# Value products at the end of every tick, and the outputs of the longer groups one tick later

## The chip, the cores and the metric

The kernel runs on one core of one Trainium2 chip. The metric is the time of one execution on the device in microseconds (us), lower is better. It is given as the median of several executions; a separate execution is recorded by the hardware profiler.

## What is computed

One decoder layer on x of 1024 tokens by 1024 features, in float32. The input is RMS-normalised and projected to queries, keys and values of three groups of heads (64 features each) and to a gate. Cut to what matters:

```
stick-breaking, 8 heads:  a[t,s] = sigmoid(z[t,s]) * prod_{s<j<t} (1 - sigmoid(z[t,j])),  s < t;   out = a @ v
forgetting,     8 heads:  p = softmax(z + L[t] - L[s]),  s <= t;                                   out = p @ v
memory,         4 heads:  p = softmax(z) over 256 memory tokens;                                   out = p @ v
y   = per-head RMSnorm(concat(out)) * silu(gate)
out = RMSnorm(x + y @ w_out)
```

z are scaled scores q.k. The first two kinds are causal: the 128 queries of block i see only keys of blocks 0 to i.

## The kernel before

Each value is split into an upper and a lower part of lower precision (`_hi` by ScalarE, `_lo` by VectorE or GpSimd), and a product is two or three matmuls of such parts. Every engine has its own instruction queue, written out by hand, and the queues meet by semaphores.

The attention runs in ten phases of 16 ticks: two for the memory heads ("mm"), then, for each of four pairs of heads, one for forgetting heads ("fx") and one for stick-breaking heads ("sb"). Tick i makes the scores of unit i: 128 queries of one head against all its keys. Four units are a group (512 queries of one head). Groups alternate between c = 1, the second half of the sequence with 8 key blocks ("longer"), and c = 0, with 4 key blocks ("shorter"). Eight more ticks (160 to 167) drain the pipeline. In each tick TensorE issues, in this order (lines 1161 to 1182): the scores of unit i (two matmuls for each chunk, L1056 and L1057, into two banks in turn); about half of the tick's share of projection work, a stream of steps of three matmuls (L904 to L906, or L949 for the output projection in the last phase), shared out by `PARTS`; from tick 38 on, the value products; the transposes of finished weights (L1070, four 128x128 blocks for a step, two banks in turn); the rest of the projection steps. Up to tick 37 the value products come behind all of this instead (`late`).

A step is one block of 128 keys of a group. It goes through these stations, each on another engine:

- TensorE, tick t: `transposes` puts the weights of the group's 512 queries turned into a T bank. It waits for the `lower_part` of the step two before.
- ScalarE, `upper_part` (L1295): copies the T bank rounded to pT, which has three places. It waits (L1294) until the value product of the step three before is done.
- VectorE, `lower_part` (L1905): writes the rest to pT.
- TensorE, tick t + 1: `values` (L1089 and L1090) adds v times pT to O_BANK, a single bank.

A longer group has two steps in each of four ticks, a shorter one two steps in every second tick. With 8m the first tick of a longer group, its own steps are transposed in ticks 8m+5 to 8m+8 and multiplied by v in 8m+6 to 8m+9; the shorter group behind it is transposed in 8m+9 and 8m+11 and multiplied in 8m+10 and 8m+12. So the last value products of a longer group stand in a tick 8(m+1)+1, and the first of the shorter group in 8(m+1)+2. Ticks of that kind, 8m+2, are 42, 50, 58 and so on to 162. No step is transposed in them.

When a group is done, `output_lo` (ScalarE, L1309) copies half of O_BANK to o_tmp, and `output` (VectorE, L1914) adds the other half into yT and counts `o_read`. `OUT_AT` says in which tick: 4g + 9 for group g. The first value product of the next group overwrites O_BANK and waits for `o_read` (L1086).

VectorE's queue in a tick (lines 2082 to 2135), as far as it matters: in fx phases `logits` of unit i (L1885, L1894); the evacuation of projection pieces that were finished in the tick before (`READ`: L1739 for V, L1772 and L1773 for K, L1764 for Q, L1776 for the gate); `output`; `lower_part` of the steps transposed in this tick; in sb phases `stick` of unit i, a scan (L1865) and a product (L1871). ScalarE's queue in a tick (lines 1481 to 1536): in sb phases the evacuations and the sigmoids of unit i (L1271, L1272), in fx phases the exponentials of unit i - 1 (L1288) and the evacuations; `output_lo`; `upper_part`.

The DMA queue of SyncE and GpSimd's queue are the same in both kernels, line by line; they see the moved instructions only through the semaphores.

Of the kernel before, what the change touches and what calls it, by code (L numbers as in the profile page):

```python
# [36 lines left out]
UNITS = 16  # L37
N_UNITS = UNITS * N_PH
N_GROUPS = N_UNITS // 4
# [13 lines left out]
def make_unit(u):  # L53
    ph, group = u // UNITS, u // 4
    kind, it = PHASES[ph]
    h, c = GROUP_OF[group % 4]
    j = u % 4
    tb = 4 * c + j
    if kind == "mm":
        row = (0 if group % 2 == 0 else 3328) + j * MEM  # L60
    else:
        row = (0 if c else 3328) + sum((4 * c + i + 1) * P for i in range(j))
    return Unit(ph, kind, it, h, c, j, tb, MEM if kind == "mm" else (tb + 1) * P, group, row)


UNIT = [make_unit(u) for u in range(N_UNITS)]
# [34 lines left out]
def t_tick(k):  # L101
    t = STEP[k]
    x = UNIT[4 * t.group]
    if x.kind == "mm":
        return 4 * t.group + 5
    return 4 * t.group + 5 + (t.s // 2 if x.c else t.s // 2 * 2)
# [1 line left out]

T_AT = [[k for k in range(len(STEP)) if t_tick(k) == i] for i in range(N_TICKS)]
PV_AT = [[k for k in range(len(STEP)) if t_tick(k) + 1 == i] for i in range(N_TICKS)]  # L110
OUT_AT = {4 * g + 9: g for g in range(N_GROUPS)}

# [211 lines left out]
def small_of(what, c, of):  # L326
    return next(n for n, p in enumerate(SMALL) if (p.what, p.c, p.of) == (what, c, of))
# [36 lines left out]
def hybrid_layer(nc, x, mem, w_tiles, w_forget, w_out, norm_w, mem_norm_w, out_norm_w, b_forget,  # L364
# [9 lines left out]
    with ExitStack() as ctx:  # L374
# [45 lines left out]
        def v_of(region):  # L420

            return region[:, 6 * S:8 * S].rearrange("p (b x c) -> p b x c", b=NB, x=4)
# [7 lines left out]
        def region_of(ph):  # L430
            return sb_heads if PHASES[ph][0] == "sb" else fx_heads
# [459 lines left out]
        def _(pe):  # L891
# [121 lines left out]
            def small(n):  # L1013
                p = SMALL[n]
                if n and p.what in ("MT", "NT"):
                    pe.wait_ge(small_done, n)
                o = banks[:, SMALL_BANK, :]
                if p.what == "MT":
                    pe.wait_ge(piece_done, piece_of("memV", p.c, None) + 1)
                    for b in range(MB):  # L1020
                        mm = pe.transpose(o[:, b * P:(b + 1) * P], mem_v_raw[p.c][:, b * P:(b + 1) * P], ident[:, :])
                elif p.what == "NT":
                    pe.wait_ge(totals_in, NT_BEFORE[n] + 1)
                    mm = pe.transpose(o[:, 0:P], totals[:, :, :].rearrange("p i f -> p (i f)"), ident[:, :])
                else:

                    return
                mm.then_inc(small_ready, 1)
# [13 lines left out]
            def scores(u):  # L1042
                t = UNIT[u]
                if u % UNITS == 0:
                    pe.wait_ge(k_dup, 64 if t.kind == "mm" else 64 + 32 * (t.ph - 1))
                    pe.wait_ge(piece_done, piece_of("memQ" if t.kind == "mm" else "Q", 1, t.ph) + 1)
                q0 = slice(t.tb * P, (t.tb + 1) * P)
                if t.kind == "mm":
                    q, k = mem_q[:, 2 * t.it + t.h, q0], mem_k[:, 2 * t.it + t.h, :, :]
                else:  # L1050
                    q, k = q_of(region_of(t.ph))[:, t.h, q0], k_of(region_of(t.ph))[:, t.h, :, :]
                for i, (c0, c1) in enumerate(spans(t.width, t.kind)):
                    g = CHUNK0[u] + i
                    read_wait(g)
                    o = banks[:, S_BANK + g % 2, 0:c1 - c0]
                    pe.matmul(o, q, k[:, 0, c0:c1], start=True, stop=False)  # L1056
                    pe.matmul(o, q, k[:, 1, c0:c1], start=False, stop=True).then_inc(s_ready, 1)  # L1057

            def transposes(n):
                t = STEP[n]  # L1060
                u = 4 * t.group
                if t.first:
                    if UNIT[u].kind == "sb":
                        pe.wait_ge(sb_p, sb_no(u + 4))
                    else:
                        pe.wait_ge(fx_p, fx_no(u + 4))
                if n >= 2:
                    pe.wait_ge(t_lo, n - 1)
                for j in range(t.j0, 4):
                    mm = pe.transpose(banks[:, T_BANK + n % 2, j * P:(j + 1) * P], p_row(u + j)[:, t.s * P:(t.s + 1) * P],  # L1070
                                      ident[:, :])
                mm.then_inc(t_ready, 1)

            def values(n):
                t = STEP[n]
                x0 = UNIT[4 * t.group]
                if x0.kind == "mm":
                    v = mem_v[:, t.s, x0.it, 2 * x0.h:2 * x0.h + 2, :].rearrange("p x c -> p (x c)")
                else:
                    v = v_of(region_of(x0.ph))[:, t.s, 2 * x0.h:2 * x0.h + 2, :].rearrange("p x c -> p (x c)")  # L1080
                if t.first and n == 0:
                    pe.wait_ge(small_done, small_of("MT", 1, None) + 1)
                if t.first and t.group % 4 == 0 and x0.kind != "mm":
                    pe.wait_ge(v_done, 2 * (x0.ph - 1))
                if t.first and t.group:
                    pe.wait_ge(o_read, t.group)  # L1086
                pe.wait_ge(t_lo, n + 1)
                cols = slice(t.j0 * P, CW)
                pe.matmul(banks[:, O_BANK, cols], v, pT[:, n % 3, 0, cols], start=t.first, stop=t.last, skip_group_check=True)  # L1089
                pe.matmul(banks[:, O_BANK, cols], v, pT[:, n % 3, 1, cols], start=False, stop=t.last,  # L1090
                          skip_group_check=True).then_inc(pv_done, 1)

            def end_outputs(n):

                m, b, first = M_ORDER[n], END_BANK[n], END_FROM[n]
                if n == 0:
                    pe.wait_ge(wo_ready[LAST - 1], 32)
                    pe.wait_ge(wo_ready[LAST], 32)
                    pe.wait_ge(sb_read, chunks_of("sb", len(CHUNK_UNIT)))
                    pe.wait_ge(ye_lo, 3)  # L1100
                elif n == 1:
                    pe.wait_ge(t_lo, len(STEP))
                else:
                    pe.wait_ge(res_sum, n - 1)
                if n == 4:
                    pe.wait_ge(ye_lo, 4)
                for e in range(first, N_PH):
                    for l, r in ((0, 0), (0, 1), (1, 0)):
                        for c in range(2):
                            mm = pe.matmul(banks[:, b + c, :], y_end[e - LAST + 1][:, l, m * P:(m + 1) * P], wo_part(e, r)[:, c, :],  # L1110
                                           start=(e == first and (l, r) == (0, 0)), stop=(e == LAST and l == 1))
                mm.then_inc(proj_out, 1)
# [48 lines left out]
            for i in range(N_TICKS):  # L1161
                if i < N_UNITS:
                    scores(i)
                for _ in range(PARTS[i] - PARTS[i] // 2):
                    next(work_left)

                late = i < 2 * UNITS + 6
                if not late:
                    for n in PV_AT[i]:
                        values(n)  # L1170

                for n in T_AT[i]:
                    transposes(n)
                for n in SMALL_AT[i]:
                    small(n)
                for _ in range(PARTS[i] // 2):
                    next(work_left)
                if late:
                    for n in PV_AT[i]:
                        values(n)  # L1180
                if i in END_AT:
                    end_outputs(END_AT[i])
            for n in (2, 3):
# [11 lines left out]
        def _(act):  # L1195
# [41 lines left out]
            def split_next(q):  # L1237
                if closes_tile(PIECE[q]) and w_follows(PIECE[q].tile):
                    act.wait_ge(piece_ready, q + 1)
                    split_hi(w_follows(PIECE[q].tile))  # L1240
# [240 lines left out]
            for i in range(N_TICKS):  # L1481
# [13 lines left out]
                for j, (_, split) in enumerate(W_OUT_AT):  # L1495
                    if i == split:
                        w_out_hi(j)
# [3 lines left out]
                for q in READ[i]:  # L1501
# [6 lines left out]
                    if not weights_first:  # L1508
                        split_next(q)
                if i in OUT_AT:  # L1510
                    output_lo(OUT_AT[i])
                for n in T_AT[i]:
# [180 lines left out]
        def _(dve):  # L1693
# [388 lines left out]
            for i in range(N_TICKS):  # L2082
# [24 lines left out]
                for n in ended:  # L2107
                    finish_small(n)
                if i in OUT_AT:
                    output(OUT_AT[i])  # L2110
                early = [n for n in SMALL_AT[i] if SMALL[n].what == "N1" and SMALL[n].of < LAST]
# [87 lines left out]
```

## Time and profile before

| | before |
|---|---|
| time, median of 3 runs (lowest to highest) | 783.72 us (783.58 to 783.74) |
| profiled execution, its own time | 784.63 us |
| its span, first to last instruction | 781.8 us |
| TensorE matmuls busy | 770.8 us, 99% of the span |
| VectorE busy | 609.5 us, 78% |
| ScalarE busy | 445.7 us, 57% |
| GpSimd busy | 262.6 us, 34% |
| TensorE clock granted | 1.0 of full speed |

The profiler's span lies inside the execution's time; the 2.8 us between them are start and end. Matmuls are pipelined: a matmul of 512 columns is shown with 0.39 us, and the next one starts 0.23 us after it. In the rows below, "0.26 <-DVE peak L1885" in brackets means that the engine was idle for 0.26 us ahead of this instruction and that the named one released it. PE is TensorE, DVE VectorE, ACT ScalarE, POOL GpSimd.

### The profile page before, as it was taken

What the parts mean: (1) busy time and instruction counts of PE and PEld (TensorE: products, weight loads), DVE (VectorE), ACT (ScalarE), POOL (GpSimd) and SP (SyncE); (2) the same over time, 40 slices, a digit from 0 to 9 for tenths busy, and PEclk for the clock granted to TensorE, in tenths of its full rate; (3) what the DMA queues carried; (4) which work ended last, traced back from release to release, by engine and by line L of the source; (5) the groups of instructions that cost most, each with busy time, mean ns of one, the idle gap of its engine ahead of it and who ended that gap; (6) DMA issues with size and microseconds to landing.
All of it is one profiled execution on the core that took longest, in us unless ns stands there. A gap on an engine that the chain in (4) does not pass through costs nothing.

```text
span 781.8 us, 11859 instructions
## 1 busy us (share of the span) xinstructions
PE 770.8 (99%) x3966; PEld 646.5 (83%) x3966; DVE 609.5 (78%) x1206; ACT 445.7 (57%) x920; POOL 262.6 (34%) x440
## 2 busy tenths in 40 slices
PE   8999999999999999999999999999999999999997
PEld 8878888888888888888888888888888888888885
DVE  6886687766789977778997877899777679885776
ACT  7767764556656555675646566565555474642233
POOL 0112724252247326223832431384225133310000
PEclk9999999999999999999999999999999999999999
DMA  9413864234125424522361443235233498235323
GB/s 346 148 49 139 274 207 123 68 82 135 68 68 143 141 55 109 135 68 68 100 176 50 122 96 107 68 95 130 93 89 85 109 370 304 95 133 178 131 101 141
DMA packets 79948, 101.64 MB, mean 130 GB/s; under 512 B 39048, under 2 KB 55432, under 8 KB 78864
## 3 DMA queue, kind: packets, MB, share of 16 engines
q1 hardware_dynamic: 79888, 100.89, 41.8%
q8 instruction: 31, 0.51, 0.3%
q14 instruction: 29, 0.24, 0.1%
HBM read 66.11 MB, written 25.85 MB: 118 GB/s over the span
## 4 chain that ended last, share of the span: by engine, by line
PE 86%; DVE 6%; DMA 2%; ACT 2%; issue 2%; POOL 1%; SPq 0%; DVEq 0%; ACTq 0%; POOLq 0%
PE banks L904 15%; PE banks L906 15%; PE banks L905 15%; PE banks L949 11%; PE banks L1070 8%; PE banks L1090 4%; PE banks L1056 4%; PE banks L1057 4%; PE banks L1089 4%; PE banks L1110 2%; PE banks L1141 1%; DMA hT<-wo_dram 1%; DVE sb_heads L1764 1%; DVE pT L1905 1%; DMA yT<-in_mem 1%
## 5 line engine op out<-in xcount | busy, mean ns | idle before, releaser
L904 PE MATMUL banks<-hT,w_parts 128*128 128x512 f32 x576 | 237.5, 412 | 0.3 <-DVE sb_heads L1764 0.2
L906 PE MATMUL banks<-hT,w_parts 128*128 128x512 f32 x576 | 225.8, 392 | 0.0
L905 PE MATMUL banks<-hT,w_parts 128*128 128x512 f32 x576 | 225.3, 391 | 0.0
L1295 ACT ACTIVATE pT<-banks 128x512 fp32r<-128x512 f32 x208 | 92.5, 498 | 120.1 <-PE banks L1070 119.8
L1905 DVE TENSOR_TENSOR pT<-banks,pT 128x512 fp32r<-128x512 f32 x208 | 108.2, 562 | 56.9 <-ACT pT L1295 55.7
L906 PEld LDWEIGHTS banks<-hT,w_parts 128*128 128x128 f32 x576 | 108.1, 188 | 24.5
L904 PEld LDWEIGHTS banks<-hT,w_parts 128*128 128x128 f32 x576 | 108.5, 188 | 16.5 <-DVE sb_heads L1764 1.0
L905 PEld LDWEIGHTS banks<-hT,w_parts 128*128 128x128 f32 x576 | 108.9, 189 | 13.5
L1563 POOL TENSOR_TENSOR w_parts<-w_raw,w_parts 128x1024 fp32r<-128x1024 f32 x34 | 82.0, 2412 | 90.4 <-ACT w_parts L1198 90.4
L1570 POOL TENSOR_SCALAR_AFFINE_SELECT work<-work 128x128 f32<-128x128 f32 x64 | 35.8, 559 | 182.2 <-ACT work L1272 182.2
L1865 DVE TENSOR_TENSOR_SCAN work<-work 128x639 f32<-128x639 f32 (+3 forms) x64 | 90.7, 1417 | 3.6 <-POOL work L1570 3.5
L1271 ACT ACTIVATE work<-banks 128x512 f32<-128x512 f32 (+2 forms) x96 | 47.5, 495 | 70.8 <-PE banks L1057 52.6
L1070 PE MATMUL banks<-ident,work 128*128 128x128 f32 x640 | 87.1, 273 | 0.0
L1070 PEld LDWEIGHTS banks<-ident,work 128*128 128x128 f32 x640 | 74.8, 140 | 10.1
L949 PE MATMUL banks<-hT,fx_heads 128*128 128x512 f32 x288 | 73.6, 394 | 0.3 <-DMA hT<-wo_dram 0.3
L949 PEld LDWEIGHTS banks<-hT,fx_heads 128*128 128x128 f32 x288 | 52.7, 188 | 10.9 <-DMA hT<-wo_dram 0.7
L1288 ACT ACTIVATE work<-work,npeak 128x640 f32<-128x640 f32 (+3 forms) x64 | 49.7, 776 | 19.0 <-DVE npeak L1894 18.7
L1871 DVE TENSOR_TENSOR work<-work 128x639 f32<-128x639 f32 (+3 forms) x64 | 52.5, 821 | 6.6
L1885 DVE CUSTOM_DVE_ANT_0 work<-banks,negL 128x512 f32<-128x512 f32 (+3 forms) x56 | 32.1, 573 | 22.0 <-PE banks L1057 20.7
L1272 ACT ACTIVATE work<-banks 128x512 f32<-128x512 f32 (+2 forms) x96 | 47.7, 497 | 0.0
L1581 POOL TENSOR_SCALAR_AFFINE_SELECT diag<-negL 128x128 f32<-128x128 f32 x64 | 20.1, 317 | 71.5 <-DVE npeak L1894 71.5
L1056 PE MATMUL banks<-sb_heads 128*128 128x256 f32 (+2 forms) x128 | 41.5, 325 | 0.1
(254 smaller groups left out, 1345.2 us busy)
## 6 DMA issues: line engine op xcount, KB each, us to landing
w_raw<-in_w_tiles SPq DMA_DIRECT2D x36, 512.0 KB, 3.7
hT<-wo_dram SPq DMA_DIRECT2D x14, 512.0 KB, 7.8
fx_heads<-fx_heads SPq DMA_DIRECT2D x8, 512.0 KB, 6.7
negL<-negL_dram SPq DMA_DIRECT2D x8, 512.0 KB, 5.4
yT_dram<-silu SPq DMA_DIRECT2D x8, 512.0 KB, 4.0
sb_heads<-sb_heads SPq DMA_DIRECT2D x8, 512.0 KB, 7.2
negL<-yT_dram SPq DMA_DIRECT2D x8, 512.0 KB, 4.5
work<-in_x SPq DMA_DIRECT2D x6, 512.0 KB, 7.4
```

The costliest lines, as they stand in the source:

```text
L904: pe.matmul(o, w[0][:, k, :], hT[:, 0, k, tok], start=(k == 0), stop=False)
L905: pe.matmul(o, w[0][:, k, :], hT[:, 1, k, tok], start=False, stop=False)
L906: mm = pe.matmul(o, w[1][:, k, :], hT[:, 0, k, tok], start=False, stop=(k == KT - 1))
L949: mm = pe.matmul(banks[:, bank_of(q + c - p.c), :], yt, wo_part(j, r)[:, c, :], start=(fresh and j == order[0] and (l, r) == (0, 0)), stop ...
L1056: pe.matmul(o, q, k[:, 0, c0:c1], start=True, stop=False)
L1070: mm = pe.transpose(banks[:, T_BANK + n % 2, j * P:(j + 1) * P], p_row(u + j)[:, t.s * P:(t.s + 1) * P], ident[:, :])
L1288: act.activation(p_row(u), p_row(u), ACT.Exp, bias=top, accum_out=total).then_inc(fx_p, 1)
L1295: act.activation(pT[:, n % 3, 0, cols], banks[:, T_BANK + n % 2, cols], ACT.Copy).then_inc(t_hi, 1)
L1563: pool.tensor_tensor(w_part(n, 1), by_tiles(w_raw_of(n)), w_part(n, 0).bitcast(F32), ALU.subtract).then_inc(w_lo, 1)
L1865: dve.tensor_tensor_scan(left, left, left, 1.0, ALU.mult, ALU.bypass).then_inc(scanned, 1)
L1871: dve.tensor_tensor(b[:, 0:w - 1], b[:, 0:w - 1], f[:, 1:w], ALU.mult).then_inc(sb_p, 1)
L1905: dve.tensor_tensor(pT[:, n % 3, 1, cols], banks[:, T_BANK + n % 2, cols], pT[:, n % 3, 0, cols].bitcast(F32), ALU.subtract).then_inc(t_lo, 1)
```

## The change

Two edits. `values` is called at the end of the tick in all ticks, where it stood there only up to tick 37; from tick 38 on it had stood between the two halves of the projection steps, ahead of the transposes. And `OUT_AT` gives causal groups with c = 1 the tick 4g + 10 instead of 4g + 9; ScalarE's `output_lo` and VectorE's `output` both go by it. Groups with c = 0 and the memory groups keep theirs.

```diff
-OUT_AT = {4 * g + 9: g for g in range(N_GROUPS)}
+OUT_AT = {4 * g + 9 + (1 if UNIT[4 * g].c and UNIT[4 * g].kind != "mm" else 0): g for g in range(N_GROUPS)}
...
                 for _ in range(PARTS[i] - PARTS[i] // 2):
                     next(work_left)
 
-                late = i < 2 * UNITS + 6
-                if not late:
-                    for n in PV_AT[i]:
-                        values(n)
-
                 for n in T_AT[i]:
                     transposes(n)
                 for n in SMALL_AT[i]:
                     small(n)
                 for _ in range(PARTS[i] // 2):
                     next(work_left)
-                if late:
-                    for n in PV_AT[i]:
-                        values(n)
+                for n in PV_AT[i]:
+                    values(n)
                 if i in END_AT:
                     end_outputs(END_AT[i])
```

## Rows read from the trace of the kernel before

**Rows 1.** The page: busy time with its share of the span; TensorE's clock in 40 slices.
```profile
PE 770.8 (99%) x3966; PEld 646.5 (83%) x3966; DVE 609.5 (78%) x1206; ACT 445.7 (57%) x920; POOL 262.6 (34%) x440
...
PEclk9999999999999999999999999999999999999999
```

**Rows 2.** Waits of TensorE: us in total, times, longest.
```profile
PE banks L1089 <- DVE pT L1905: 0.9, 2, 0.6
```

**Rows 3.** Timeline (start us, us, instruction) of TensorE, ticks 66 and 67.
```profile
285.99 0.39 PE L1056 MATMUL banks<-fx_heads 128*128 128x512 f32 x1
...
287.48 0.39 PE L1089 MATMUL banks<-pT,sb_heads 128*128 128x512 f32 x1
...
288.28 0.40 PE L904 MATMUL banks<-hT,w_parts 128*128 128x512 f32 x1
...
288.98 0.39 PE L1056 MATMUL banks<-fx_heads 128*128 128x512 f32 x1
```

**Rows 4.** Timeline of VectorE, ticks 65 and 66.
```profile
284.63 0.69 DVE L1914 TENSOR_TENSOR yT<-banks,o_tmp 64x512 f32<-64x512 f32 x1 [0.79 <-ACT o_tmp L1309]
285.36 1.16 DVE L1905 TENSOR_TENSOR pT<-banks,pT 128x512 fp32r<-128x512 f32 x2
286.78 0.69 DVE L1885 CUSTOM_DVE_ANT_0 work<-banks,negL 128x512 f32<-128x512 f32 x1 [0.27 <-PE banks L1057]
...
288.50 0.71 DVE L1739 STREAM_TRANSPOSE work<-banks 128x512 f32<-128x512 f32 x1
```

**Rows 5.** Timeline of ScalarE, tick 65.
```profile
284.50 0.96 ACT L1295 ACTIVATE pT<-banks 128x512 fp32r<-128x512 f32 x2
```

**Rows 6.** Timeline of VectorE and of TensorE, end of tick 74.
```profile
318.07 0.69 DVE L1773 TENSOR_TENSOR sb_heads<-banks,sb_heads 64x512 fp32r<-64x512 f32 x1
...
318.23 0.39 PE L1056 MATMUL banks<-fx_heads 128*128 128x512 f32 x1
```

**Rows 7.** Timeline of TensorE, start of ticks 138 and 139.
```profile
601.24 0.39 PE L1056 MATMUL banks<-fx_heads 128*128 128x512 f32 x1
...
604.92 0.39 PE L1056 MATMUL banks<-fx_heads 128*128 128x512 f32 x1
```

**Rows 8.** Timeline of TensorE, start of ticks 90 and 91.
```profile
388.43 0.39 PE L1056 MATMUL banks<-sb_heads 128*128 128x512 f32 x1
...
393.46 0.39 PE L1056 MATMUL banks<-sb_heads 128*128 128x512 f32 x1
```

**Rows 9.** Timeline of TensorE, start of ticks 82 and 83.
```profile
347.40 0.39 PE L1056 MATMUL banks<-sb_heads 128*128 128x512 f32 x1
...
353.25 0.39 PE L1056 MATMUL banks<-sb_heads 128*128 128x512 f32 x1
```

**Rows 10.** Timeline of VectorE, then of TensorE, ticks 145 to 147.
```profile
636.27 1.16 DVE L1905 TENSOR_TENSOR pT<-banks,pT 128x512 fp32r<-128x512 f32 x2
...
639.19 1.04 DVE L1871 TENSOR_TENSOR work<-work 128x767 f32<-128x767 f32 x1
640.15 0.67 DVE L1776 SCALAR_TENSOR_TENSOR w_raw<-w_raw,banks 128x512 f32<-128x512 f32 x1
...
637.11 0.47 PE L1089 MATMUL banks<-pT,fx_heads 128*128 128x512 f32 x1 [0.62 <-DVE pT L1905]
...
638.80 0.40 PE L1056 MATMUL banks<-sb_heads 128*128 128x512 f32 x1
```

**Rows 11.** Timeline of TensorE: start of tick 65, and a projection step in tick 91.
```profile
281.21 0.50 PE L1056 MATMUL banks<-fx_heads 128*128 128x512 f32 x1 [0.26 <-DVE peak L1885]
...
397.10 0.49 PE L1070 MATMUL banks<-ident,work 128*128 128x128 f32 x3
397.50 0.50 PE L904 MATMUL banks<-hT,w_parts 128*128 128x512 f32 x1
```

**Rows 12.** Groups of TensorE by line: count, busy us, mean ns, idle before.
```profile
L1141 PE MATMUL banks<-ident,work 128*128 128x128 f32 x48 | 7.2, 272 | 0.0
L1147 PE MATMUL banks<-ident 128*128 128x128 f32 x36 | 6.5, 365 | 1.7 <-POOL ident L1651 1.7
```

## Prediction

> **What bounds the kernel now.** I read the page first. TensorE is busy for 770.8 of 781.8 us, at a granted clock that is full in every slice [rows 1]; its 11 us without work hold both ends of the kernel too. Then the waits of TensorE: the value products (L1089) waited 0.9 us in all for VectorE [rows 2]. So the kernel is bound by the rate at which TensorE goes through its queue. What removes neither TensorE work nor a TensorE wait gives nothing, and a wait that a new order puts into that queue is paid in full, because nothing behind it was late. The change adds and removes no instruction. It reorders, so the question is which wait comes last at each moved place. For that I read the timeline tick by tick, TensorE beside VectorE. A tick starts with its first score product (L1056).
>
> **Part 1, value products to the tick's end.** Up to tick 37 they stood there already, so only ticks 38 to 162 change. The work itself is the same wherever it stands: 0.80 us for the pair of steps of tick 66 (287.48 to 288.28) [rows 3].
>
> What comes free later is a buffer. pT has three places, and `upper_part` of the second step transposed in a tick waits (L1294) for the first value step of the same tick. That one stood ahead of the transposes and now ends the tick. In tick 65 VectorE did both `lower_part`s from 285.36 to 286.52 [rows 4]. Now the second waits: tick 65 ends at 285.99 [rows 3]; the last value step, 128 columns, takes a seventh of 0.80 us, and a 512-column matmul's row lasts 0.39 us, so the first value step is done at about 286.1. Half of ScalarE's 0.96 us for two [rows 5], 0.07 us between engines and VectorE's 0.55 us (the shorter of its two) follow: the second `lower_part` ends at 287.19, that is 1.20 us after the next tick's start. I use this 1.20 below. The transposes that need it come in the tick behind that, after score products and a projection step.
>
> Alone this costs between 0 (VectorE has room) and 0.7 us a tick (287.19 less 286.52, where VectorE already ends last). The latter holds at the turns from a stick-breaking to a softmax phase: TensorE stood for VectorE at 281.21 [rows 11]. I take 0.6 us at two such turns, 0.3 at the third (its tick has one projection step more) and, as an estimate, 0.1 at each of two opposite turns: +1.7 us. Against it, in ticks 59, 91 and 123 a projection step had a wait of its own: three transposes take 0.33 us, but the step came 0.40 us behind them and took 0.50 us instead of 0.39 [rows 11]. The new wait of part 2, one tick ahead of it, covers that: about 0.2 each, -0.7 with rounding upward. Sum +1.0 us.
>
> **Part 2, the output of a longer group a tick later.** Sixteen times 0.69 us of VectorE (L1914), behind ScalarE's L1309, go from tick 8m+1 to 8m+2. Nothing is added. But O_BANK is one bank: `values` of the first step of the shorter group behind it waits for `o_read` (L1086), and that step is due in the same tick 8m+2, now at its end. Behind it in TensorE's queue stand the next scores and all the rest. Before, the output of tick 65 ended at 285.32 [rows 4] and the product began at 287.48 [rows 3]: 2.2 us of room. Now VectorE must first get through tick 8m+2.
>
> Ticks 66 and 98, softmax with a `V` piece to evacuate. `logits` and transpose ran from 286.78 to 289.21, 2.43 us [rows 4]; they now start at 287.12 and end at 289.55. Output 0.72, 0.07 to TensorE: 290.34. TensorE is ready at 288.98 less 0.80 = 288.18 [rows 3]. Wait 2.16 us, plus 0.1 for the restart (a matmul behind a wait lasts 0.50 instead of 0.39 us [rows 11]): 2.26.
>
> Ticks 74 and 106, with a `K` piece: VectorE is through with it at 318.76, so hand-over at 319.55 against 318.23 less 0.80 [rows 6]: 2.12, with the restart 2.22. These four: **9.0 us**.
>
> Softmax ticks 42, 130 and 138 without a piece: tick 138 starts at 601.24, `lower_part` ends at 602.44, `logits` 1.74 us later at 604.18 (from L1885 to L1739 in tick 66 [rows 4]), hand-over 604.97, against 604.92 less 0.80 [rows 7]. With the restart 0.95, three times: **2.9 us**.
>
> Stick-breaking ticks 58, 90 and 122: the output goes behind scan and product of the unit before, which end 2.80 us after the second `lower_part` (637.43 to 640.23 in tick 145 [rows 10]). Tick 90 starts at 388.43: 389.63, then 392.43, hand-over 393.22, against 393.46 less 0.80 [rows 8]. With the restart 0.66, three times: **2.0 us**.
>
> Ticks 50, 82 and 114 are longer: 347.40 gives 348.60, 351.40, hand-over 352.19, against 353.25 less 0.80 = 352.45 [rows 9]. Room 0.26: **0**, at worst 0.5 each.
>
> Tick 146: VectorE is late already, and TensorE stood 0.62 us for its `lower_part` until 637.11. That wait goes. But the `lower_part`s end at 636.70 (0.73 earlier, the output is gone from ahead of them), scan and product at 639.50, the gate piece (L1776) at 640.09, hand-over 640.88; with 0.80 of value products and 0.1 of restart the next tick starts at 641.78 instead of 638.80 [rows 10]: **3.0 us**, net of the wait that goes. Ticks 154 and 162 lie in kind between tick 90 and tick 138; I take 0.75 each: **1.5 us**.
>
> Sum: 9.0 + 2.9 + 2.0 + 3.0 + 1.5 + 1.0 = 19.4 us on the profiled execution's 784.63: 804.0. The runs shown have their median 0.9 us lower, at 783.72: **803.1**.
>
> **Rivals.**
> (a) Not slower: the moved outputs end in time. Then only gains are left, tick 146's wait (0.9 with what follows it) and the 0.7 of ticks 59, 91 and 123: 783.7 - 1.6 = 782.1. It decides where VectorE reaches L1914 in tick 66: by 287.4 instead of 289.6. For it: ticks 50, 82 and 114 have room. Against: the code puts `logits` and the piece, 2.43 us, ahead of the output, and VectorE stood for tick 66's score products until 286.78 [rows 4].
> (b) Only half: set free by one wait, ScalarE and VectorE run ahead, and the later ones shrink. If all but the first of each phase halve, some 9 us go: 794. Against: each wait is counted from score products that TensorE issues behind the previous wait.
> (c) More: the late `lower_part`s also hold up transposes. Twelve waits of 0.4 us: 808.
> (d) The clock. It is full throughout [rows 1], and in the causal part no idle time was as long as the 3 us forecast for tick 146. At the start 36 small matmuls took 6.5 us, 365 ns each; later ones 272 [rows 12]. A stretch like it at 1.2 GHz behind tick 146 costs half of 6.5: 803.1 + 3 = 806.
> By the Trainium skill (TensorE: Matmul & The Clock Gate, Why this matters for your kernels) gaps between bursts of matmuls are what lowers the clock in the middle of a kernel; by it (d) would deserve more. The rows show the clock full after every gap so far.
>
> **How the numbers follow.** Forecast 0.77, (a) 0.07, (b) 0.06, (c) 0.08, (d) 0.02. The range, 796 to 809, leaves out (a), (b) and tails. Below, the small waits (ticks 42, 58, 90, 122, 130, 138, 154, 162) come out at nothing: -6.4. Above stand (c) and half a microsecond more. About 0.2% is what a measurement of this kernel tells from no change. Faster by more 0.04, within 0.03 (both from (a)), slower 0.93.
>
> **What would show it.** TensorE waits at L1089 for DVE L1914, some 13 times, 16 to 18 us in all, four near 2.2 and one near 3; full clock; unchanged matmul time. If L1914 ends before the product is due in tick 66, I am wrong altogether. Waits at L1070 for DVE L1905 speak for (c), and waits that shrink within a phase for (b).

## The result, and the profile after

| | before | after |
|---|---|---|
| time, median | 783.67 us (783.58 to 783.74) | 810.33 us (809.98 to 812.93) |
| ratio after / before | | 1.0344, 95% interval 1.0329 to 1.0359 |
| profiled execution, its own time | 784.63 us | 810.17 us |
| its span | 781.8 us | 808.4 us |

The change makes the kernel 3.4% slower. The forecast was 803.1 us with a range of 796 to 809, so the direction and the main mechanism were right, and the size was 7.2 us too small, just outside the range.

The page of the kernel after, against [rows 1]. TensorE executes the same 3966 matmuls, yet is busy 8.6 us longer, and 29 us of the span are without work instead of 11:

```profile
PE 779.4 (96%) x3966; PEld 647.1 (80%) x3966; DVE 610.7 (76%) x1206; ACT 451.3 (56%) x920; POOL 264.1 (33%) x440
...
PEclk9999999999999999999999999999999999999999
```

The other engines' busy times moved by 6 us at most, so nothing else got more work. The row of clocks looks as it did before, and hides something (below).

The waits of TensorE (who was waited for: us in total, times, longest), against [rows 2]:

```profile
PE banks L1089 <- DVE yT L1908: 13.9, 12, 3.4
PE banks L904 <- DVE fx_heads L1767: 2.6, 3, 0.9
PE banks L1056 <- DVE peak L1879: 2.3, 5, 0.7
```

The first row is the wait that the prediction is about: the value product stands for the output (L1908 here, L1914 before; behind the edit VectorE's and ScalarE's lines are 6 lower). The second was not foreseen: a projection step waits for VectorE's evacuation of a K piece (L1767, before L1773). Nothing of the kind is in the kernel before.

Tick 66, TensorE and then VectorE, against [rows 3] and [rows 4] (start us, us, instruction, idle before and who ended it):

```profile
289.65 0.44 PE L1056 MATMUL banks<-fx_heads 128*128 128x512 f32 x1
...
291.67 0.40 PE L906 MATMUL banks<-hT,w_parts 128*128 128x512 f32 x1
293.95 0.50 PE L1089 MATMUL banks<-pT,sb_heads 128*128 128x512 f32 x1 [1.88 <-DVE yT L1908]
...
294.86 0.39 PE L1056 MATMUL banks<-fx_heads 128*128 128x512 f32 x1
```

```profile
288.36 0.69 DVE L1899 TENSOR_TENSOR pT<-banks,pT 128x512 fp32r<-128x512 f32 x1 [0.84 <-ACT pT L1289]
290.27 0.56 DVE L1899 TENSOR_TENSOR pT<-banks,pT 128x384 fp32r<-128x384 f32 x1 [1.21 <-ACT pT L1289]
290.74 0.68 DVE L1879 CUSTOM_DVE_ANT_0 work<-banks,negL 128x512 f32<-128x512 f32 x1
...
292.46 0.71 DVE L1733 STREAM_TRANSPOSE work<-banks 128x512 f32<-128x512 f32 x1
293.20 0.69 DVE L1908 TENSOR_TENSOR yT<-banks,o_tmp 64x512 f32<-64x512 f32 x1
```

This is the chain that was forecast, link by link. The second `lower_part` ends at 290.83, that is 1.18 us after the tick's start (forecast 1.20). `logits`, then the V piece, then the output, which ends at 293.89, 0.06 us before the value product. The tick lasts 294.86 - 289.65 = 5.21 us instead of 2.99: +2.2 (forecast 2.26).

The missed wait, in tick 88. TensorE and then VectorE, after:

```profile
390.74 0.40 PE L906 MATMUL banks<-hT,w_parts 128*128 128x512 f32 x1
391.99 0.50 PE L904 MATMUL banks<-hT,w_parts 128*128 128x512 f32 x1 [0.85 <-DVE fx_heads L1767]
...
392.78 0.40 PE L1089 MATMUL banks<-pT,sb_heads 128*128 128x512 f32 x1
```

```profile
391.24 0.69 DVE L1767 TENSOR_TENSOR fx_heads<-banks,fx_heads 64x512 fp32r<-64x512 f32 x1
```

And the same place in the kernel before:

```profile
380.51 0.34 PE L1090 MATMUL banks<-pT,sb_heads 128*128 128x384 f32 x1
380.69 0.49 PE L1070 MATMUL banks<-ident,work 128*128 128x128 f32 x3
...
381.48 0.40 PE L906 MATMUL banks<-hT,w_parts 128*128 128x512 f32 x1
381.72 0.40 PE L904 MATMUL banks<-hT,w_parts 128*128 128x512 f32 x1
```

```profile
380.81 0.69 DVE L1773 TENSOR_TENSOR fx_heads<-banks,fx_heads 64x512 fp32r<-64x512 f32 x1
```

A step that starts a Q projection needs the bank that the K evacuation frees. Before, it came at 381.72 and the evacuation had ended at 381.50: 0.22 us of room, behind 0.8 us of value products. After, those products stand behind the step, not ahead of it. The evacuation itself is later too: it ends 4.64 us after its tick's start (387.29), where it ended 4.27 us after it (377.23) before.

Last, the clock, read in stretches (stretch, its length, busy time of PE, PEld, DVE, ACT and POOL with instructions, granted clock, DMA). The kernel after, around the ends of ticks 74 and 98, and in tick 146:

```profile
323.00:326.70 3.70, 1.76 (x9) 1.19 (x8) 2.25 (x6) 3.31 (x6) 2.53 (x2) 1.00 0.00 0
326.80:330.10 3.30, 3.30 (x9) 2.52 (x9) 1.84 (x7) 0.00 (x0) 1.54 (x2) 0.50 0.78 231
330.20:334.00 3.80, 3.80 (x23) 3.23 (x21) 1.08 (x5) 3.21 (x8) 0.29 (x1) 1.00 0.97 209
439.00:442.70 3.70, 1.82 (x8) 1.17 (x7) 3.05 (x10) 2.05 (x5) 0.29 (x1) 1.00 0.09 16
442.90:446.10 3.20, 3.20 (x10) 2.63 (x9) 1.30 (x4) 0.00 (x0) 0.00 (x0) 0.50 0.36 61
446.30:450.00 3.70, 3.70 (x20) 3.05 (x19) 1.70 (x9) 2.56 (x6) 0.29 (x1) 1.00 0.00 0
661.00:664.00 3.00, 0.93 (x5) 0.84 (x6) 2.86 (x7) 0.00 (x0) 0.00 (x0) 1.00 1.11 362
```

Shortly behind the waits of ticks 74 and 98 TensorE ran at 0.50 of its clock, 1.2 instead of 2.4 GHz: 9 and 10 matmuls, where the stretches of 3.8 and 3.7 us behind hold 23 and 20. The 40 slices of the page are 20 us long, and 3.4 us at half speed leave a slice at 0.92, which it prints as 9. The clock is not the same in every execution: three of the four of the changed kernel took 809.98 to 810.48 us at a mean granted clock of 0.992 to 0.994, the fourth 812.93 us at 0.990. The kernel before had 0.998 to 1.000.

Where the 26.6 us of span went, tick by tick (each tick's length is the distance of its first score product from the next tick's; after less before):

| where | forecast | measured |
|---|---|---|
| waits for the output in ticks 8m + 2 | 18.4 | 18.0 |
| Q step behind the K evacuation, ticks 56, 88, 120 | none | 3.5 (1.15, 1.13, 1.18) |
| clock at half behind ticks 74 and 98 | none (rival d: 3, behind tick 146) | 3.2 |
| turns of phases, ticks 48, 64, 80, 96, 112, 128 | 1.7 | 2.1 |
| shorter ticks 59, 91, 123 | -0.7 | -0.4 |
| sum | 19.4 | 26.4 |

(The expectations below count the first row with 17.3 us, without the whole of ticks 154 and 162.)

### The profile page after: what moved, and what is told of

It reads as the page before. It is cut to its first block, busy times and chain, and to the rows that moved or that the text cites. A ratio compares the mean times of both kernels' runs of the same rounds, so it can differ in the third digit from the quotient of the medians.

```text
span 808.4 us, 11859 instructions
## 1 busy us (share of the span) xinstructions
PE 779.4 (96%) x3966; PEld 647.1 (80%) x3966; DVE 610.7 (76%) x1206; ACT 451.3 (56%) x920; POOL 264.1 (33%) x440
## 4 chain that ended last, share of the span: by engine, by line
PE 78%; DVE 13%; ACT 4%; issue 3%; DMA 1%; SPq 0%; DVEq 0%; ACTq 0%
PE banks L904 13%; PE banks L906 13%; PE banks L905 13%; PE banks L949 10%; PE banks L1070 8%; PE banks L1089 4%; PE banks L1056 4%; PE banks L1090 4%; PE banks L1057 4%; DVE work L1859 3%; PE banks L1110 2%; DVE work L1879 2%; DVE work L1865 1%; DVE pT L1899 1%; DVE yT L1908 1%
## 5 line engine op out<-in xcount | busy, mean ns | idle before, releaser
L1289 ACT ACTIVATE pT<-banks 128x512 fp32r<-128x512 f32 x208 | 99.6, 501 | 186.5 <-PE banks L1070 104.4
L1899 DVE TENSOR_TENSOR pT<-banks,pT 128x512 fp32r<-128x512 f32 x208 | 112.7, 564 | 95.2 <-ACT pT L1289 93.7
L904 PEld LDWEIGHTS banks<-hT,w_parts 128*128 128x128 f32 x576 | 108.9, 189 | 21.2 <-DVE fx_heads L1767 3.9
L1557 POOL TENSOR_TENSOR w_parts<-w_raw,w_parts 128x1024 fp32r<-128x1024 f32 x34 | 83.9, 2468 | 92.5 <-ACT w_parts L1192 92.5
L1859 DVE TENSOR_TENSOR_SCAN work<-work 128x639 f32<-128x639 f32 (+3 forms) x64 | 95.3, 1489 | 0.2
L1564 POOL TENSOR_SCALAR_AFFINE_SELECT work<-work 128x128 f32<-128x128 f32 x64 | 32.9, 514 | 189.3 <-ACT work L1266 189.3
L1070 PEld LDWEIGHTS banks<-ident,work 128*128 128x128 f32 x640 | 76.1, 140 | 13.8
L1070 PE MATMUL banks<-ident,work 128*128 128x128 f32 x640 | 86.7, 272 | 0.0
L1865 DVE TENSOR_TENSOR work<-work 128x639 f32<-128x639 f32 (+3 forms) x64 | 54.9, 858 | 6.6
L1879 DVE CUSTOM_DVE_ANT_0 work<-banks,negL 128x512 f32<-128x512 f32 (+3 forms) x56 | 32.1, 573 | 25.2 <-PE banks L1057 23.9
L1089 PE MATMUL banks<-pT,sb_heads 128*128 128x512 f32 (+1 forms) x112 | 39.3, 357 | 5.9 <-DVE yT L1908 5.5
```

The source lines that it names most:

```text
L904: pe.matmul(o, w[0][:, k, :], hT[:, 0, k, tok], start=(k == 0), stop=False)
L1289: act.activation(pT[:, n % 3, 0, cols], banks[:, T_BANK + n % 2, cols], ACT.Copy).then_inc(t_hi, 1)
L1557: pool.tensor_tensor(w_part(n, 1), by_tiles(w_raw_of(n)), w_part(n, 0).bitcast(F32), ALU.subtract).then_inc(w_lo, 1)
L1859: dve.tensor_tensor_scan(left, left, left, 1.0, ALU.mult, ALU.bypass).then_inc(scanned, 1)
L1865: dve.tensor_tensor(b[:, 0:w - 1], b[:, 0:w - 1], f[:, 1:w], ALU.mult).then_inc(sb_p, 1)
L1899: dve.tensor_tensor(pT[:, n % 3, 1, cols], banks[:, T_BANK + n % 2, cols], pT[:, n % 3, 0, cols].bitcast(F32), ALU.subtract).then_inc(t_lo, 1)
```

## The experiments

Theory T is this table. The first four runs take it apart: each edit alone, the output put elsewhere, and the idle time filled. All ratios are to the kernel before.

**1. Value products at the end, outputs as before (v_only).**

```diff
-OUT_AT = {4 * g + 9 + (1 if UNIT[4 * g].c and UNIT[4 * g].kind != "mm" else 0): g for g in range(N_GROUPS)}
+OUT_AT = {4 * g + 9: g for g in range(N_GROUPS)}
```

> Only the first edit: value products at the tick's end in all ticks, outputs of all groups in tick 4g + 9 as before. Theory T: of the 26.6 us that the changed kernel lost, 17.3 are waits of the value products for the moved outputs, 3.2 a clock at half speed, and 6.1 come from the late value products alone. Here no value product waits for an output (before: none; changed kernel: 13.9 us for VectorE L1908), the clock is full, and the wait of the Q projection step for VectorE's K evacuation (L1767, 2.6 us in all) stays. But VectorE's queue now holds an output ahead of the lower_parts in the very tick whose last instructions are the value products it needs: up to 1.8 us late in 16 ticks, of which 0 to 0.7 us each reaches TensorE. 783.7 + 6.1 = 790 at least, 801 at most, 795 taken. Rival R1 (the outputs' tick is what matters little, the value products' place is nearly all of the loss): over 803.

Measured: 798.57 us, ratio 1.0190 (1.0175 to 1.0205), within T's bounds, 3.6 above the value taken. Full clock, and no wait for an output at L1089. VectorE in ticks 65 and 66:

```profile
290.56 0.69 DVE L1908 TENSOR_TENSOR yT<-banks,o_tmp 64x512 f32<-64x512 f32 x1 [2.93 <-ACT o_tmp L1303]
291.28 1.16 DVE L1899 TENSOR_TENSOR pT<-banks,pT 128x512 fp32r<-128x512 f32 x2
```

VectorE stands 2.93 us for an output whose products come last in the tick, with both `lower_part`s queued behind it. What TensorE waits for is then VectorE's work that comes late: reading the scores (L1879), and the evacuations of the gate (L1770) and of a Q projection (L1758):

```profile
PE banks L1056 <- DVE peak L1879: 3.0, 7, 0.7
PE banks L904 <- DVE silu L1770: 2.6, 3, 0.9
PE banks L904 <- DVE fx_heads L1758: 2.5, 3, 0.8
```

So the first edit without the second costs 15 us. What follows for rival R1: it fails, since over 11 us of the loss need the second edit.

**2. Outputs a tick later, value products as before (o_only).**

```diff
-OUT_AT = {4 * g + 9: g for g in range(N_GROUPS)}
+OUT_AT = {4 * g + 9 + (1 if UNIT[4 * g].c and UNIT[4 * g].kind != "mm" else 0): g for g in range(N_GROUPS)}
```

> Only the second edit: outputs of the 16 longer groups a tick later, value products where they were, ahead of the transposes. Theory T: the value product of tick 8m + 2 is asked for about 0.7 us earlier than in the changed kernel (the second half of the projection steps lies between), and VectorE hands over about 0.35 us earlier (no late lower_part). So the 16 waits grow by some 0.35 us each: 17.3 + 5.6 = 23 us, and the clock falls after the longest of them, 1.6 us each, two to five times: 810 to 815, 812 taken. The Q step's wait is gone. Rival R1 (the place of the value products is nearly all of the loss): under 795.

Measured: 818.85 us, 1.0451 (1.0434 to 1.0469). Slower than both edits together, as T has it and R1 excludes, and 4 us above T's bound. Waits of TensorE, and the stretches behind ticks 74 and 106, in tick 146 and behind it:

```profile
PE banks L1089 <- DVE yT L1914: 27.2, 16, 4.3
```

```profile
327.10:330.40 3.30, 3.30 (x10) 2.72 (x9) 0.34 (x1) 0.07 (x1) 1.71 (x3) 0.50 0.60 190
...
477.30:480.50 3.20, 3.20 (x10) 2.61 (x9) 0.19 (x1) 0.09 (x1) 1.74 (x3) 0.50 0.60 172
665.00:668.30 3.30, 0.00 (x0) 0.00 (x0) 3.17 (x4) 0.52 (x2) 1.10 (x2) 1.00 1.11 345
668.40:671.70 3.30, 3.28 (x9) 2.70 (x10) 1.09 (x4) 0.00 (x0) 0.00 (x0) 0.50 1.02 408
```

All 16 value products wait, those of ticks 50, 82 and 114 too (1.6 us each, against 0.1 in the changed kernel), and three times, behind ticks 74, 106 and 146, the clock halves. My 0.35 us for a wait's growth was too small, because the expectation takes the value product as asked for 0.7 us earlier in every tick. That is one projection step, as in the softmax ticks; in ticks 58, 90 and 122 two steps stand between the two places, in ticks 50, 82 and 114 three (2.1 us). These ticks grew by 1.2 and by 1.5 us each. The Q step's wait is gone, so it belongs to the first edit.

**3. The output behind the lower_parts (placed).** Value products at the end; the output of a longer group is back in tick 4g + 9, behind `upper_part` in ScalarE's queue and behind `lower_part` in VectorE's. (In stick-breaking ticks VectorE's `stick` still follows it, so it is not the last thing of the tick, as the expectation has it.) VectorE's part of the edit, cut; ScalarE's is the same around `output_lo` and `upper_part`:

```diff
+                out_late = i in OUT_AT and UNIT[4 * OUT_AT[i]].c and UNIT[4 * OUT_AT[i]].kind != "mm"
-                if i in OUT_AT:
+                if i in OUT_AT and not out_late:
                     output(OUT_AT[i])
...
                 for n in T_AT[i]:
                     lower_part(n)
+                if out_late:
+                    output(OUT_AT[i])
```

> The changed kernel with the outputs of the longer groups back in tick 4g + 9, but as the last thing of that tick in the queues of ScalarE (behind upper_part) and VectorE (behind lower_part). Theory T: no lower_part is held up by an output, and the output is done about 2.0 us after the start of tick 8m + 2, long before its value product. So the 13.9 us of waits for VectorE L1908 go, with them their restarts and both clock falls: 810.3 - 17.3 - 3.2 = 789.8; logits of tick 8m + 2 begin 1.2 us later than before, which may cost up to 0.3 us at 16 ticks: 789 to 795. Rival R2 (the late lower_parts and what they hold up are the larger part of the loss): over 800.

Measured: 792.59 us, 1.0113 (1.0098 to 1.0128), inside T's 789 to 795; rival R2 (over 800) fails. The clock is full and no value product waits for an output:

```profile
PE banks L1056 <- DVE peak L1882: 2.6, 5, 0.7
...
PE banks L904 <- DVE fx_heads L1770: 2.3, 3, 0.8
```

18 us of the loss go when the outputs alone are put elsewhere: the waits and both clock falls, 21.2 us, less some 3 us that other ticks cost more (ticks 51, 59, 83, 91, 115 and 123 0.3 us each, against the kernel before). 9 us stay with the late value products and the outputs at this place.

**4 and 5. The idle time filled (filled, filled2).** The changed kernel with matmuls of ident by ident, whose result nobody reads, ahead of the value products in the ticks with the long waits. The code is that of filled2, cut; in filled, `FILL_AT` names ticks 66, 74, 98 and 106, with 14 calls each; in filled2 it gives 8 calls to these four and 13 to tick 146.

```diff
+                if i in FILL_AT and PV_AT[i]:
+                    pe.wait_ge(t_lo, PV_AT[i][0] + 1)
+                    for _ in range(FILL_AT[i]):
+                        pe.matmul(banks[:, T_BANK + PV_AT[i][0] % 2, 0:P], ident[:, :], ident[:, :], start=True, stop=True)
                 for n in PV_AT[i]:
                     values(n)
```

> The changed kernel with 14 matmuls of 128 columns (ident times ident into the T bank that the value product's step has left, result unused) ahead of the value products in ticks 66, 74, 98 and 106, where TensorE stands idle for 2.2 us. They take about 1.5 us of that idle time and cost nothing by themselves. Theory T (it is the idle gap that lets the clock fall): the granted clock is full throughout, the waits for VectorE L1908 stay apart from these four, and the time is 810.3 - 3.2 = 807.1. Rival R3 (the clock falls for another reason, the gaps are not it): two stretches at half clock stay, 810.3.

Measured: 813.28 us, 1.0378 (1.0362 to 1.0393), neither 807 nor 810. The trace explains it: each call gave two matmuls, 28 in a gap of some 2 us, taking 3.3 us. Ticks 66, 74, 98 and 106 got longer by 0.9 us each for that. In the profiled execution ticks 127 and 149 took 0.6 and 0.8 us more as well, the latter behind a wait of 1.0 us for a transfer; the filling does not explain these two. Both clock falls are gone, but one stands behind tick 146, whose 3.4 us of idle time had no filling and where the clock had held in the changed kernel (last row of its stretches above):

```profile
662.00:665.30 3.30, 0.52 (x2) 0.48 (x3) 3.10 (x6) 0.00 (x0) 0.59 (x2) 1.00 1.08 368
665.50:668.70 3.20, 3.20 (x10) 2.61 (x9) 3.06 (x3) 1.60 (x4) 0.00 (x0) 0.50 1.07 386
```

So the amount was mended:

> The run before this one of the same idea put 28 matmuls of 0.12 us into each gap where 14 were meant, 3.3 us of work into gaps of 2.2, and a fall of the clock came behind tick 146 instead. Here 16 such matmuls (1.9 us) stand in the gaps of ticks 66, 74, 98 and 106 of the changed kernel and 26 (3.0 us) in that of tick 146, each a little shorter than its gap. Theory T (the idle time of TensorE is what lets the clock fall, and a fall costs 1.3 to 1.6 us): full clock throughout, every wait for VectorE's output still paid, 810.3 - 2.9 = 807.4, with 806.5 to 808.5 as bounds. Rival R3 (the falls have another cause): two falls stay, 810.3.

Measured: 806.64 us, 1.0294 (1.0277 to 1.0311), the 807.4 of T within 0.8. R3 (810.3) fails. The clock is full to the last tick, and all four executions ran at a mean granted clock of 0.998 or 0.999; tick 75 is 1.56 us shorter, tick 99 1.28, tick 98 0.25, together 3.1 us, and the ticks with the filling kept their lengths (tick 98 apart). The kernel does 90 matmuls more than the changed one and is 3.7 us faster.

**6 and 7. What holds up the Q step (q88, q87).** Both start from the kernel of experiment 3 and move the value products ahead of the transposes again, in three ticks each: q88 in ticks 56, 88 and 120, q87 in the ticks before them. Theory T2 says that the Q step waits mainly because it is asked for earlier, and in the smaller part because the K evacuation ends later.

```diff
+                late = i not in (56, 88, 120)
+                if not late:
+                    for n in PV_AT[i]:
+                        values(n)
                 for n in T_AT[i]:
                     transposes(n)
...
-                for n in PV_AT[i]:
-                    values(n)
+                if late:
+                    for n in PV_AT[i]:
+                        values(n)
```

> The kernel with the outputs put behind the lower_parts (792.6), and in ticks 56, 88 and 120 alone the value products ahead of the transposes again. Theory T2: the Q projection step there waits mainly because the projection steps are asked for 0.8 us earlier once the value products no longer stand ahead of them (at 3.6 us after the tick's start, where they were asked for at 4.4 us before), and only 0.4 us because VectorE's K evacuation ends later (4.54 instead of 4.27). So the wait falls from about 1.0 to 0.1 us three times: 792.6 - 2.7 = 789.9. Rival R4 (it is the late place in pT, that is the value products of the tick before): no gain, 792.6.

> The counterpart: in ticks 55, 87 and 119 alone, the ticks before, the value products ahead of the transposes again. Theory T2: the second lower_part and all that VectorE does behind it come 0.3 to 0.4 us earlier in ticks 56, 88 and 120, and the Q step's wait shrinks by as much, 0.3 us three times: 792.6 - 1.0 = 791.6. Rival R4: the whole wait goes, 792.6 - 3.0 = 789.6.

Measured: q88 790.18 us, 1.0084 (1.0068 to 1.0100), as T2 says (789.9). q87, with 55, 87 and 119 in the tuple, 792.70 us, 1.0117 (1.0102 to 1.0132): no gain, where T2 had 1.0 and R4 3.0. In q87 TensorE still waits for the K evacuation:

```profile
PE banks L904 <- DVE fx_heads L1775: 2.4, 3, 0.9
```

In q88 the same wait is gone from the list; the step starts 0.49 us behind the matmul ahead of it instead of 1.15:

```profile
384.67 0.40 PE L906 MATMUL banks<-hT,w_parts 128*128 128x512 f32 x1
385.16 0.50 PE L904 MATMUL banks<-hT,w_parts 128*128 128x512 f32 x1
```

So most of the wait comes from the step being asked for earlier, and R4 fails. Not all of it: ticks 56, 88 and 120 of q88 are still 0.35 us each longer than in the kernel before, since the K evacuation still ends late. T2's second part fails as well: restoring the products of the tick before does not give VectorE back its 0.4 us. Why not, VectorE of q87 shows, ticks 86 to 88, and beside it GpSimd:

```profile
376.23 0.69 DVE L1907 TENSOR_TENSOR pT<-banks,pT 128x512 fp32r<-128x512 f32 x1 [0.65 <-ACT pT L1294]
376.84 1.88 DVE L1867 TENSOR_TENSOR_SCAN work<-work 128x383 f32<-128x383 f32 x1
378.82 2.50 DVE L1873 TENSOR_TENSOR work<-work 128x383 f32<-128x383 f32 x1
...
381.67 1.14 DVE L1907 TENSOR_TENSOR pT<-banks,pT 128x512 fp32r<-128x512 f32 x2
```

```profile
377.86 3.05 POOL L1565 TENSOR_TENSOR w_parts<-w_raw,w_parts 128x1024 fp32r<-128x1024 f32 x1
```

The second `lower_part` of tick 86 still waited for its place in pT, and then a product that took 0.65 us in the kernel before took 2.50, until 0.4 us after a long GpSimd instruction had ended. In the kernel before, the same product was done at 373.68, before the long GpSimd instruction began (374.80). The changed kernel has it as q87 has:

```profile
384.72 2.50 DVE L1865 TENSOR_TENSOR work<-work 128x383 f32<-128x383 f32 x1
```

```profile
383.77 3.04 POOL L1557 TENSOR_TENSOR w_parts<-w_raw,w_parts 128x1024 fp32r<-128x1024 f32 x1
```

VectorE of q87 begins the `lower_part`s at 381.67, 0.32 us after tick 88's start (381.35); before, it was 0.09 us ahead of it. So the lateness here comes from farther back than the products of tick 87: a late `lower_part` of tick 86 pushes VectorE's scan and product beside the GpSimd instruction. That is read from rows; no run moves the GpSimd instruction.

**8. Value products right behind the transposes (placed_tvb).** Experiment 3's kernel, with the value products ahead of the second half of the projection steps in all ticks.

```diff
-                for _ in range(PARTS[i] // 2):
-                    next(work_left)
                 for n in PV_AT[i]:
                     values(n)
+                for _ in range(PARTS[i] // 2):
+                    next(work_left)
```

> The kernel with the outputs behind the lower_parts, and in all ticks the value products directly behind the transposes, ahead of the second half of the projection steps. Theory T2: the projection steps are asked for as late as in the kernel before, so the Q step's waits go (3 us), and a place in pT comes free 0.5 to 1.4 us earlier than at the tick's end, so most of the turns' cost goes (ticks 48, 64, 80, 96, 112, 128: 2.4 us in all) and some of ticks 51, 59, 83, 91, 115 and 123 (2.0 us): 784.5 to 788, 786 taken. Rival R5 (any place behind the transposes costs the same): 791 to 793.

Measured: 785.20 us, 1.0018 (1.0009 to 1.0027); T2 786, R5 (791 at least) fails. TensorE's longest waits between the kernel's two ends:

```profile
PE banks L949 <- DMA hT<-wo_dram: 1.4, 1, 1.4
PE banks L1056 <- DVE peak L1882: 1.0, 3, 0.4
```

The Q step's wait and most of the costs at the turns are gone, and the product of tick 87 takes 0.65 us again; ticks 56, 88 and 120 are 1.0 us shorter each than in experiment 3. Of the 9 us that the late value products cost in experiment 3, nearly all comes from standing behind the projection steps, not from standing behind the transposes. Of what is left, 1.05 us in the profiled execution stand in tick 149, behind the wait for a transfer in the first row.

**9. The same place, with the outputs a tick later (after_tvb).** The edit of experiment 8 on the changed kernel.

> The changed kernel, outputs a tick later, with the value products directly behind the transposes and ahead of the second half of the projection steps. In ticks 8m + 2 no step is transposed, so there the value product stands where it stood before, and waits for the output as long as with the second edit alone (27.2 us in all, falls of the clock with it); the Q step's wait and the turns' cost go. Theory T: about 818, slower than the changed kernel although all that the late value products cost is gone, since at the tick's end they let 0.7 us more work pass ahead of the wait. Rival (the costs of the two edits simply add): 810.3 - 9 = 801.

Measured: 817.12 us, 1.0430 (1.0407 to 1.0453), T's 818; the costs of the edits do not add.

```profile
PE banks L1089 <- DVE yT L1908: 25.3, 16, 3.6
```

The tick's end, bad for the projection steps, is good for the wait: it lets one to three projection steps, 0.7 to 2.1 us, pass ahead of it. The four executions spread from 816.06 us at a mean granted clock of 0.995 to 820.65 at 0.989.

**10 and 11. Can the kernel before be improved in this direction (four_ticks, before_placed)?** The first adds `or i in (58, 90, 122, 146)` to the condition `late` of the kernel before. The second gives it the edit of experiment 3 and nothing else.

> The kernel before with the value products at the tick's end in four ticks more, 58, 90, 122 and 146, and nothing else. These are the only ticks in which a later value product could bring something: in the changed kernel ticks 59, 91 and 123 became 0.10 to 0.15 us shorter, and with the outputs in tick 8m + 1 tick 146 became 0.48 to 0.77 us shorter, since there the value product waited 0.62 us for its lower_part. Expected 0.4 + 0.6 = 1.0 us less than before: 782.7, at the edge of what can be measured. Rival: the time comes back elsewhere, no difference.

> The kernel before with only the outputs of the longer groups behind upper_part and lower_part in their tick 8m + 1, value products ahead of the transposes as before. No value product waits for an output, the wait of tick 146 for its lower_part (0.9 us with what follows) goes, and logits of tick 8m + 2 start up to 0.4 us later, which costs TensorE nothing or 0.1 us: 782.8 to 784.0. Rival: late logits cost as much as in the kernel with late value products (ticks 67 and 99 there: 0.22 each, 51, 83 and 115: 0.35 each): 785.

Measured: four_ticks 783.74 us, 1.0000 (0.9991 to 1.0009); before_placed 785.03 us, 1.0012 (1.0003 to 1.0021). Both expectations missed, both rivals held. In the first, tick 146 is 0.81 us shorter and tick 148 is 0.78 longer, and ticks 59, 91 and 123 did not move. In the second, tick 146 has a new wait in place of the old one:

```profile
638.04 0.50 PE L1089 MATMUL banks<-pT,fx_heads 128*128 128x512 f32 x1 [0.86 <-DVE yT L1917]
```

I had taken away the wait for the `lower_part` and not asked when the output, now behind it, would be done. No version that I ran beats the kernel before.

## Why the prediction missed

- **What bounds the kernel.** Right. A wait put into TensorE's queue was paid in full: in the table above, the waits and the 3.2 us of lowered clock behind two of them add up to the loss.
- **Part 2, the outputs.** Right in mechanism and size, 18.4 against 18.0: ticks 66, 74, 98 and 106 came to 9.0 (9.0 forecast), ticks 42, 130 and 138 to 2.7 (2.9), ticks 58, 90 and 122 to 1.7 (2.0), ticks 50, 82 and 114 to 0.3 (0), tick 146 to 2.9 (3.0), ticks 154 and 162 to 1.4 (1.5). Experiment 3 removes these waits. The 1.20 us from a tick's start to the end of the second `lower_part` carried it. (`logits` from L1885 to L1739 are 1.72 us in the rows, not 1.74; it changes nothing.)
- **Part 1, the value products: this step failed.** The prediction says "What comes free later is a buffer" and follows pT alone. It did not ask what comes *earlier*. The second half of the projection steps moved ahead by the length of the value products, 0.8 us, and in ticks 56, 88 and 120 the room ahead of the Q step was 0.22 us. Together with a K evacuation that ends 0.37 us later, behind a VectorE product stretched from 0.65 to 2.50 us, that costs 3.5 us, half of what is missing. Experiment 6 takes back two thirds of it by restoring the order in these three ticks; experiment 8 takes back all of it by moving the steps back behind the products. The rows for the 0.8 us and the 0.22 us were in the trace of the kernel before.
- **Part 1, the rest.** The turns cost 2.1 us for 1.7 (tick 48, costed at 0.1 as an opposite turn, took 0.56), and ticks 59, 91 and 123 gave back 0.4 for 0.7, where "rounding upward" had no row behind it.
- **Rival (d), the clock: a term that the sum put at nothing.** It had a chance of 0.02 and was placed behind tick 146, on the ground that no idle time was as long as 3 us. The falls came behind waits of 1.9 us, twice, 3.2 us in all, and none came behind the 3.4 us. By the Trainium skill (TensorE: Matmul & The Clock Gate, Why this matters for your kernels) gaps between bursts of matmuls lower the clock in the middle of a kernel; experiment 5, which fills them and has a full clock, agrees. My sentence set against it, that the clock was full after every gap so far, rested on short gaps: behind the first 10 us of the kernel before, the longest wait of TensorE was 0.62 us. I had four gaps of 2.2 us in my own forecast and asked the question only of the fifth. The price was off the other way: 3 us a fall, against 1.5 to 1.6 measured. It was taken from the 36 small matmuls at the start, where the profile shows the granted clock at 1.00.
- **Rivals (a), (b) and (c).** Nothing shrank within a phase, and nothing was in time, so (a) and (b) fell. (c) gave almost the right time (808) for another reason: no wait at L1070 for a `lower_part` appears.
- **The range.** Its upper end, 809, was (c) and half a microsecond. It held no term for a step that comes earlier, nor (d) and (c) together.

What stays open: why the clock held behind the waits of ticks 66 and 106 and fell behind those of 74 and 98, of the same length. The mean clock differs between executions of one kernel (0.990 to 0.994), so the falls may not come in the same ticks each time; only one execution was traced.

## What to carry to other kernels

When an instruction is moved back in the queue that bounds the kernel, cost both sides: who gets its result later, and which instructions behind it are now asked for earlier, each against the room it had. Two edits that meet at one buffer don't add: read each alone and both together. And a new wait of 2 us on TensorE should be priced with a fall of its clock (here 1.5 to 1.6 us), as a chance for every such wait and not only for the longest.

## What the runs showed of the hardware

**The clock fell behind waits of about 2 us, but not behind each.** The idle time ahead of the value products in the five ticks with the longest waits:

| kernel | idle in ticks 66, 98 / 74, 106 / 146 | clock at half behind |
|---|---|---|
| changed kernel | 1.9 / 1.9 / 3.4 us | 74, 98 |
| outputs alone later | 2.4 / 2.4 / 4.3 | 74, 106, 146 |
| outputs later, products behind transposes | 2.3 / 2.3 / 3.6 | 98, 146 |
| filled with 28 matmuls | filled / filled / 3.4 | 146 |
| filled with 16 and 26 | filled | none |

Each row is one profiled execution. The same 3.4 us of tick 146 brought a fall in one kernel and none in another. A fall cost 1.5 to 1.6 us where the tick lengths show it by itself (1.56 behind tick 74 of the changed kernel). Behind waits of 1.0 to 1.5 us (nine in the second kernel of the table) there was none.

**VectorE stands still beside some GpSimd instructions.** A VectorE product of 128 x 383 took 0.65 us in the kernel before, and 2.50 in q87 beside the 3.05 us of GpSimd above. The kernel before has it too, where a VectorE instruction on 128 x 32 elements, about 0.2 us elsewhere, ends with the GpSimd one:

```profile
374.91 2.31 DVE L1704 TENSOR_SCALAR head<-head 128x32 f32<-128x32 f32 x1
```

```profile
374.80 2.38 POOL L1563 TENSOR_TENSOR w_parts<-w_raw,w_parts 128x1024 fp32r<-128x1024 f32 x1
```

By the Trainium skill (GPSIMD Engine Reference, 1. Specifications) the two engines share their SBUF interfaces, and VectorE instructions with two SBUF inputs contend there; the trace agrees for the product of two SBUF operands, 2.50 us instead of 0.65. A VectorE addition with one operand in PSUM is not held up: `lower_part` on 128 x 256 took 0.42 us inside such a GpSimd instruction (at 217.81 us in the kernel before) as elsewhere. No run here changed it, so the cause is read from rows and not shown by an experiment.
